# Odd blocks' output in the samples' bank, the samples' softmax over blocks 14 to 17, keys two blocks ahead, and one of three sample-key products on VectorE

## The chip, the cores and the metric

The kernel runs on one core of one Trainium2 chip. The metric is the device time of one launch in microseconds (us); lower is better. "Before" is the kernel without the change, "after" the kernel with it. Engines: TensorE (PE, with its weight loads PEld), VectorE (DVE), ScalarE (ACT), GpSimd (POOL), and SyncE (SP), which here only issues DMAs.

## The reference, cut to what matters

One inference step of one hybrid decoder layer, for a prompt of 2048 tokens and for 8 samples of 4 new tokens each, all fp32:

```
z = rmsnorm(x) @ w_in            -> recurrence input, gate, q, k, v
A: causal conv, RG-LRU recurrence, * gelu(gate)
B: for (window, dilation) in ((128, 1), (512, 4), (2048, 16)):
       lse_p, o_p = attention over the last window/dilation + 1 keys at that dilation
   out = sum_p softmax_p(lse_p) * o_p
x = x + concat[A, B] @ w_out
x = x + (gelu(causal_dwconv3(h @ w_gate)) * (h @ w_up)) @ w_down,  h = rmsnorm(x)
```

The prompt's attention works in bands of 128 queries against the band's own and the previous 128 keys. The samples attend to a cache of 2048 past keys and values each, of which the three patterns pick 9 groups of 128, and to their own new tokens. There are 8 heads of 64.

## The kernel before, in words

The kernel has four stages on one core: the input projection with the recurrence (to about 540 us in the profile), attention (541 to 983 us), the output projection, and the feed-forward part. The change touches attention only. All engines run programs written out by hand, each in its own order; semaphores are the only links between them.

Attention is a sequence of 48 blocks of 128 queries. Blocks 0 to 15 are the dilation-4 pattern (`order` 0), 16 to 31 the dilation-16 pattern (`order` 1), 32 to 47 the dense one (`order` 2). Within an order a block has k = idx // 4 and n = idx % 4 (relative to the order). In order 0 the blocks n = 1 to 3 have 256 keys (`prev`), n = 0 has 128; in order 1 all have 128. Every block has four steps t, two heads each.

For each step: TensorE makes the scores in PSUM bank t (`scores`, L2150); VectorE adds the mask and finds the row's extreme (`mask_max`, L1427, two instructions a step); ScalarE takes the exponential (`exps`, L876); TensorE transposes the probabilities into bank 4 or 5 (`turn`, L2162); ScalarE (even t) or VectorE (odd t, `turned`, L1438) copies them to SBUF; TensorE multiplies by the values into bank 6 (`values`, L2174 and L2175). At the end of the block VectorE copies 16 statistics (L1575) and then the block's output from bank 6 to `ob` (L1576), and signals `o_out`; `values` of the next block waits for it. Scores run three steps ahead of values, masks three, exponentials two, transposes one, so that an engine's work within block u belongs partly to block u+1.

Before a block can be scored, its keys are gathered into `keys_row` by GpSimd (`copy_keys`, L1990) one block ahead, and its queries into `qp` by ScalarE (L751) or, for blocks of order 1, by VectorE (`copy_q`, L1472).

Alongside run the samples. In blocks 0 to 15 one unit of past keys (a sequence pair's half of the channels, `past`, 1152 KB) and the matching queries (`qb`, 512 KB) are loaded per block by SP, into two alternating buffers. GpSimd multiplies keys by queries in three instructions of 128x1024 elements (L2004, and L2006 twice, in place), and signals `sk_prod` after each. VectorE sums each product over a head (L1483, three `tensor_reduce` instructions): products 0 and 1 at t = 2 and 3 of the block, product 2 at t = 0 of the next one, and then signals `past_used`, which lets SP load the unit after next. GpSimd's product 0 of a block waits for `sk_step`, the first reduction of the block before.

After 8 units half of the samples' scores are complete, and `sample_step` turns them into probabilities in bank 7: new keys' scores and transposes on TensorE, mask, minimum, scaling on VectorE (L1510 to L1523), the exponential on ScalarE (L939), transposes back, copies by ScalarE. This is done within block 12 for the first half and within block 16 for the second. In blocks 16 to 31 the past values are loaded in the same way, `spread_out` lays out the probabilities on VectorE, and `sample_values` on TensorE (L2236) multiplies, at the end of each block.

SP issues in a fixed order per block u: load the values of u+1 (L493, after all products of u-1), load `past` (L496) and `qb` (L499) for u+1 (after `past_used` of u-1), then store `ob` (L523, after `o_out` of u).

Of the kernel before, what the change touches and what calls it, by code (L numbers as in the profile page):

```python
# [30 lines left out]
P = 128  # L31
# [93 lines left out]
def build(nc, a, o):  # L125
    with ExitStack() as ctx:
# [271 lines left out]
        def softmax_of(b):  # L398

            return None if b.n else {(0, 3): 0, (1, 0): 1}.get((b.order, b.k))  # L400
# [285 lines left out]
        def _(e):  # L686
# [216 lines left out]
            def body(cur, nxt):  # L903
                y = cur.idx - 32
                if sequences_done(cur) is not None:
                    sample_rows(sequences_done(cur))
                if nxt and nxt.order != 1:

                    if cur.idx > 0:
                        e.wait_ge(qk_done, 4 * cur.idx)  # L910
                    copy_q(nxt)
                for t in range(4):
                    b, i = ahead_by(cur, nxt, t, 2)
                    if b:
# [4 lines left out]
                    if softmax_of(cur) is not None:  # L919
                        sample_step(softmax_of(cur), t)  # L920
# [10 lines left out]
            def sample_step(g, t):  # L931
                mine = slice(P * g, P * g + P)
                if t == 0:

                    e.wait_ge(new_scored, g + 1)
                    e.activation(turned_s[0:SMP, 3, mine], bank[7][0:SMP, 3 * P:], ACT.Copy).then_inc(st_copied, 1)
                if t == 2:
                    e.wait_ge(sm_step, 7 * g + 3)
                    e.activation(smp_p[:], smp_p[:], ACT.Exp, bias=smp_m[:, 2:3], scale=-1.0, accum_out=smp_m[:, 3:4]).then_inc(sm_exp, 1)  # L939
                if t == 3:  # L940

                    e.wait_ge(p_turned, g + 1)
                    e.activation(turned_s[:, 0:3, mine], bank[7][:, 0:3 * P].rearrange("p (k c) -> p k c", k=3), ACT.Copy)
                    e.activation(turned_s[0:SMP, 3, mine], bank[7][0:SMP, 3 * P:], ACT.Copy).then_inc(pt_copied, 1)
# [289 lines left out]
        def _(e):  # L1234
# [240 lines left out]
            def sample_keys(b, t):  # L1475
# [10 lines left out]
                if t == 2:  # L1486
# [12 lines left out]
            def sample_step(g, t):  # L1499
                def step(ins, n):  # L1500
                    ins.then_inc(sm_step, 1)
                    e.wait_ge(sm_step, 7 * g + n)

                if t == 1:

                    e.wait_ge(st_turned, g + 1)
                    e.wait_ge(smp_loaded, 48)
                    if g:
                        e.wait_ge(p_turned, g)
                    e.tensor_tensor_reduce(smp_p[:, 0:3 * P], bank[7][:, 0:3 * P], past_mask[:], 1.0, POS, ALU.add, ALU.min,  # L1510
                                           smp_m[:, 0:1]).then_inc(sm_step, 1)
                    new = bank[7][:, 3 * P:3 * P + SMP].rearrange("p (o k) -> p o k", o=1).broadcast_to([P, 3, SMP])
                    step(e.tensor_tensor_reduce(smp_p[:, 3 * P:].rearrange("p (o k) -> p o k", o=3), new, new_mask[:, g], 1.0, POS,
                                                ALU.add, ALU.min, smp_m[:, 1:2]), 2)
                    step(e.tensor_tensor(smp_m[:, 2:3], smp_m[:, 0:1], smp_m[:, 1:2], ALU.min), 3)
                if t == 2:

                    e.wait_ge(sm_exp, g + 1)
                    step(e.reciprocal(smp_m[:, 3:4], smp_m[:, 3:4]), 4)
                    step(e.tensor_scalar(smp_p[:], smp_p[:], smp_m[:, 3:4], None, ALU.mult), 5)  # L1520
                    new = [smp_p[:, 3 * P + SMP * i:3 * P + SMP * (i + 1)] for i in range(3)]
                    step(e.tensor_tensor(new[1], new[1], new[2], ALU.add), 6)
                    e.tensor_tensor(new[0], new[0], new[1], ALU.add).then_inc(sm_step, 1)  # L1523

            def spread_out(b):
# [4 lines left out]
                if softmax_of(b) == 1:  # L1530
                    e.wait_ge(pt_copied, 2)
                    e.wait_ge(spread_zeroed, 2)
# [6 lines left out]
                e.tensor_copy(to[0:SMP, 32 + 2 * SS * 40:], turned_s[0:SMP, 3, mine]).then_inc(spread_ready, 1)  # L1539

            def body(cur, nxt):
# [5 lines left out]
                for t in range(4):  # L1547
# [6 lines left out]
                    if softmax_of(cur) is not None:  # L1554
                        sample_step(softmax_of(cur), t)
                    if cur.order == 1 and cur.n % 2 == 0 and t == 3:
                        spread_out(cur)
                    if t == 0 and cur.order < 2 and 0 < cur.idx <= 16:
                        sample_keys(BLOCKS[cur.idx - 1], 4)
                    if cur.order == 0 and t >= 2:  # L1560
# [8 lines left out]
                e.wait_ge(pv_done, 4 * cur.idx + 4)  # L1569
                if cur.order < 2 or y < 2:  # L1570
                    e.wait_ge(os_stored[par], 16 * (2 * cur.turn + cur.n // 2))
                else:
                    e.wait_ge(y_turned, y - 1)
                if cur.order < 2:
                    e.tensor_copy(ob[par][:, D_ATT:].rearrange("p (s h) -> p s h", s=2), st[:, cur.n])  # L1575
                e.tensor_copy(ob[par][:, 0:D_ATT], bank[6][:]).then_inc(o_out, 1)  # L1576
# [292 lines left out]
        def _(e):  # L1869
# [116 lines left out]
            def copy_keys(b):  # L1986

                if b.idx:
                    e.wait_ge(qk_done, 4 * b.idx - 4)
# [26 lines left out]
            e.wait_ge(smp_q_ready, 1)  # L2016
            attention(body)
# [51 lines left out]
        def _(e):  # L2069
# [95 lines left out]
            def values(b, t):  # L2165
                u = 4 * b.idx + t
                e.wait_ge(pt_ready[t % 2], u // 2 + 1)
                if t == 0:
                    e.wait_ge(vb_loaded[b.n], 16 * b.turn + 16)
                    e.wait_ge(o_out, b.idx)  # L2170
                for hd in range(2):
                    h = slice((2 * t + hd) * HD, (2 * t + hd + 1) * HD)
                    if b.prev:
                        e.matmul(bank[6][:, h], pt[t % 2][:, hd, 0], vb[:, (b.n - 1) % 4, h], start=True, stop=False)  # L2174
                    last = e.matmul(bank[6][:, h], pt[t % 2][:, hd, 1], vb[:, b.n, h], start=not b.prev, stop=True)  # L2175
# [17 lines left out]
            def sample_step(g, i):  # L2193
                mine = slice(P * g, P * g + P)
                if i == 0:
                    e.wait_ge(smp_q_ready, 1)
                    if g:
                        e.wait_ge(pt_copied, g)
                    else:
                        e.wait_ge(q_rows_ready, 1)  # L2200
                    for t in range(JT):
                        last = e.matmul(group(bank[7][0:SMP, 3 * P:])[:, :, 2 * t:2 * t + 2], kT[:, t, 0:SMP],
                                        smp_q[:, t, 16 * g:16 * g + 16, :], start=True, stop=True)
                    last.then_inc(new_scored, 1)
                if i == 1:
                    e.wait_ge(st_copied, g + 1)
                    e.wait_ge(past_used, 8 * g + 8)
                    for p in range(3):
                        e.transpose(bank[7][:, p * P:(p + 1) * P], turned_s[:, p, mine], ident[:])
                    e.transpose(bank[7][:, 3 * P:3 * P + SMP], turned_s[0:SMP, 3, mine], ident[0:SMP, 0:SMP]).then_inc(st_turned, 1)  # L2210
                if i == 3:
                    e.wait_ge(sm_step, 7 * g + 7)
                    for p in range(3):
                        e.transpose(bank[7][:, p * P:(p + 1) * P], smp_p[:, p * P:(p + 1) * P], ident[:])
                    e.transpose(bank[7][0:SMP, 3 * P:], smp_p[:, 3 * P:3 * P + SMP], ident[:]).then_inc(p_turned, 1)
# [32 lines left out]
            def body(cur, nxt):  # L2248
                y = cur.idx - 32
                for t in range(4):  # L2250
                    if softmax_of(cur) is not None:
                        sample_step(softmax_of(cur), t)
# [11 lines left out]
                if cur.order == 1:  # L2264
# [227 lines left out]
```

## Time and profile before

| | us |
|---|---|
| median of 3 runs | 2758.95 (2750.85 to 2759.04) |
| the profiled execution's own time | 2758.7 |
| its span | 2757.0 |
| TensorE busy | 2624.9 (95%) |
| VectorE busy | 2098.2 (76%) |
| ScalarE busy | 1520.6 (55%) |
| GpSimd busy | 476.7 (17%) |
| mean granted TensorE clock | 0.972 |

The span is the time from the first to the last instruction of one profiled execution. The shares are averages over stages with different limits; over the whole span TensorE is nearly full, but in blocks 0 to 15 of the attention no engine is. A row of a timeline gives the start, the duration, the engine, the line, the operation with its tensors and shapes, and, in brackets, how long the engine sat idle before it and what ended that.

### The profile page before, as it was taken

The page shows a single profiled execution, that of the slowest core. Times are in us where ns is not written, and L with a number is a line of the kernel's source. Part 1 is how long each engine was busy: PE and PEld are TensorE (multiplying, and loading weights), DVE is VectorE, ACT ScalarE, POOL GpSimd, SP SyncE. Part 2 cuts the span into 40 slices and gives each one's busy share as a digit, 9 for nine tenths or more (in the row PEclk, how much of TensorE's full clock was granted, in tenths as well). Part 3 has the DMA queues.
Part 4 walks back from the last instruction along what each step waited for, and adds up shares of the span by engine and source line. Part 5 has one row for each costly group of instructions (what it writes and reads, how often), then busy time and mean ns, then how long its engine had stood idle before and what let it go on. Part 6 is the DMA issues. An engine that isn't in the chain of part 4 may idle for free.

```text
span 2757.0 us, 44297 instructions
## 1 busy us (share of the span) xinstructions
PE 2624.9 (95%) x15584; PEld 2552.5 (93%) x15584; DVE 2098.2 (76%) x3894; ACT 1520.6 (55%) x2983; POOL 476.7 (17%) x616
## 2 busy tenths in 40 slices
PE   8999999788899989979999899999999899999998
PEld 7999999777789989979999899999999899999997
DVE  7999998678777758789898888988888735455463
ACT  6766776566567744355555555555555524334241
POOL 2343344487312420000000000000000000000000
PEclk9999999888899999989999999999999999999999
DMA  5344444466574458833432233323433265456432
GB/s 182 120 162 162 133 150 148 134 214 215 183 258 130 119 175 295 301 117 128 151 107 101 95 136 115 109 94 103 177 105 109 98 256 192 169 205 223 164 115 96
DMA packets 192440, 430.43 MB, mean 156 GB/s; under 512 B 20980, under 2 KB 117108, under 8 KB 188132
## 3 DMA queue, kind: packets, MB, share of 16 engines
q1 hardware_dynamic: 145312, 367.55, 39.3%
q10 hardware_dynamic: 44676, 51.62, 5.7%
q0 software_dynamic: 2240, 8.52, 0.8%
q8 instruction: 122, 2.00, 0.3%
q14 instruction: 90, 0.74, 0.1%
HBM read 350.47 MB, written 77.17 MB: 155 GB/s over the span
## 4 chain that ended last, share of the span: by engine, by line
PE 73%; DVE 14%; issue 5%; DMA 4%; ACT 3%; POOL 0%; SPq 0%; ACTq 0%; DVEq 0%; POOLq 0%
PE bank L2339 11%; PE bank L2340 11%; PE bank L2341 11%; PE bank L2072 10%; PE bank L2073 10%; PE bank L2074 10%; PE bank L2150 5%; PE bank L2175 2%; DVE w_lo L1244 2%; PE bank L2162 2%; PE bank L2174 1%; DMA stage<-in_w 1%; DVE d L1407 1%; DVE xT L1252 1%; PE bank L2236 1%
## 5 line engine op out<-in xcount | busy, mean ns | idle before, releaser
L2339 PE MATMUL bank<-b_hi,w_hi 128*128 128x348 f32 x2016 | 654.2, 325 | 32.5 <-ACT u2s L1122 17.6
L2341 PE MATMUL bank<-b_hi,w_lo 128*128 128x348 f32 x2016 | 651.3, 323 | 0.0
L2340 PE MATMUL bank<-b_lo,w_hi 128*128 128x348 f32 x2016 | 651.3, 323 | 0.0
L2339 PEld LDWEIGHTS bank<-b_hi,w_hi 128*128 128x128 f32 x2016 | 382.1, 190 | 35.4 <-issue 30.9
L2340 PEld LDWEIGHTS bank<-b_lo,w_hi 128*128 128x128 f32 x2016 | 381.8, 189 | 0.2 <-issue 0.2
L2341 PEld LDWEIGHTS bank<-b_hi,w_lo 128*128 128x128 f32 x2016 | 381.6, 189 | 0.0
L2072 PE MATMUL bank<-ff_hi,w_hi 128*128 128x416 f32 x960 | 340.4, 355 | 7.2 <-DVE ff_lo L1786 7.2
L2073 PE MATMUL bank<-ff_lo,w_hi 128*128 128x416 f32 x960 | 337.3, 351 | 0.0
L2074 PE MATMUL bank<-ff_hi,w_lo 128*128 128x416 f32 x960 | 335.4, 349 | 0.0
L1153 ACT ACTIVATE w_hi<-stage 128x1024 fp32r<-128x1024 f32 x120 | 126.9, 1057 | 338.1 <-PE bank L2074 308.4
L2072 PE MATMUL bank<-h_hi,w_hi 128*128 128x416 f32 x800 | 288.1, 360 | 19.3 <-DVE h_lo L1257 19.3
L1791 DVE TENSOR_TENSOR w_lo<-stage,w_hi 128x1024 fp32r<-128x1024 f32 x120 | 147.0, 1226 | 202.7 <-ACT w_hi L1153 202.6
L2074 PE MATMUL bank<-h_hi,w_lo 128*128 128x416 f32 x800 | 285.7, 357 | 0.0
L2073 PE MATMUL bank<-h_lo,w_hi 128*128 128x416 f32 x800 | 283.1, 354 | 0.0
L1036 ACT ACTIVATE w_hi<-s_sum 128x512 fp32r<-128x512 f32 x288 | 181.0, 630 | 176.4 <-PE bank L2341 168.8
L1641 DVE TENSOR_TENSOR w_lo<-s_sum,w_hi 128x512 fp32r<-128x512 f32 x288 | 197.6, 688 | 47.6 <-ACT w_hi L1036 39.1
L1036 ACT ACTIVATE w_hi<-stage 128x512 fp32r<-128x512 f32 x216 | 136.2, 632 | 171.0 <-PE bank L2341 164.3
L1244 DVE TENSOR_TENSOR w_lo<-stage,w_hi 128x1024 fp32r<-128x1024 f32 x140 | 190.5, 1361 | 37.7 <-ACT w_hi L692 37.3
L876 ACT ACTIVATE pm<-pm,st 128x256 f32<-128x256 f32 (+1 forms) x384 | 173.1, 452 | 57.3 <-DVE st L1427 48.8
L1427 DVE CUSTOM_DVE_ANT_0 pm<-bank,band 128x256 f32<-128x256 f32 (+1 forms) x384 | 124.6, 362 | 99.9 <-PE bank L2150 99.3
L2072 PEld LDWEIGHTS bank<-ff_hi,w_hi 128*128 128x128 f32 x960 | 180.4, 188 | 10.7 <-issue 8.5
L2074 PEld LDWEIGHTS bank<-ff_hi,w_lo 128*128 128x128 f32 x960 | 180.7, 188 | 2.8
(281 smaller groups left out, 5454.0 us busy)
## 6 DMA issues: line engine op xcount, KB each, us to landing
stage<-in_w SPq DMA_DIRECT2D x404, 512.0 KB, 3.4
past<-in_past SPq DMA_DIRECT2D x32, 1152.0 KB, 6.3
ff_in<-gated_rows SPq DMA_DIRECT2D x15, 1664.0 KB, 9.3
gated_rows<-ucb SPq DMA_DIRECT2D x72, 174.0 KB, 1.9
vb<-out_v SPq DMA_DIRECT2D x48, 256.0 KB, 3.1
attention_rows<-ob SPq DMA_DIRECT2D x32, 264.0 KB, 2.1
oc<-attention_rows SPq DMA_DIRECT2D x16, 528.0 KB, 4.0
hp<-normed_rows SPq DMA_DIRECT2D x3, 2784.0 KB, 12.8
```

Source lines behind the costliest of these rows:

```text
L876: ins = e.activation(v, v, ACT.Exp, bias=st[:, b.n, 0, 2 * t + hd:2 * t + hd + 1], scale=-1.0, accum_out=st[:, b.n, 1, 2 * t + hd:2 * t + ...
L1036: e.activation(half(w_hi, q), raw_weight(i, k), ACT.Copy).then_inc(hi_ready, 1)
L1244: e.tensor_tensor(w_lo[s][:], stage[s % STAGE][:], w_hi[s][:].bitcast(F32), ALU.subtract).then_inc(lo_ready, 1)
L1641: e.tensor_tensor(half(w_lo, q), raw_weight(i, k), half(w_hi, q).bitcast(F32), ALU.subtract).then_inc(lo_ready, 1)
L1791: e.tensor_tensor(w_lo[s][:], stage[s][:], w_hi[s][:].bitcast(F32), ALU.subtract).then_inc(lo_ready, 1)
L2072: e.matmul(out, w_hi[s][:, k], hi, start=start, stop=False)
L2073: e.matmul(out, w_hi[s][:, k], lo, start=False, stop=False)
L2074: return e.matmul(out, w_lo[s][:, k], hi, start=False, stop=stop)
L2150: last = e.matmul(bank[t][:, 2 * P * (hd + 1) - n:2 * P * (hd + 1)], qp[b.n % 2][:, t, hd], keys, start=True, stop=True)
L2339: e.matmul(out, hi, b_hi[j][:, kb], start=begins and kb == 0, stop=False, skip_group_check=True)
L2340: e.matmul(out, hi, b_lo[j][:, kb], start=False, stop=False, skip_group_check=True)
L2341: last = e.matmul(out, lo, b_hi[j][:, kb], start=False, stop=kb == KH - 1, skip_group_check=True)
```

## The change

Five things, all in the attention stage:

- The output of the odd blocks below 14 is accumulated in bank 7, which the samples use only later; the other blocks stay in bank 6. `values` of block b waits for the output copy of block b-2 instead of b-1 in blocks 1 to 14. Where a block and the next have different banks, VectorE copies the output at t = 0 of the next block, after that block's mask and its copy of transposed probabilities, instead of at the end of its own.
- The samples' softmax steps are spread: blocks 14 and 15 for the first half, 16 and 17 for the second. The sample values of block 16 are multiplied at the end of block 17, with those of 17.
- GpSimd gathers keys two blocks ahead, behind its products instead of ahead of them.
- Of the three sample-key products, product 2 moves to VectorE, at t = 0 of the block; products 0 and 1 stay on GpSimd. GpSimd's product 0 waits for `past_used` (all three reductions of the block before) instead of the first one.
- VectorE's reductions move: product 2's at t = 1 of the same block, 0's at t = 2, 1's at t = 3. In block 0 all four steps stand after the block's own work.

```diff
+        def out_bank(b):
+            return 7 if b.idx < 14 and b.idx % 2 else 6
+        def bank_free(b):
+            return b.idx if b.idx > 14 else max(b.idx - 1, 0)
+        def copied_later(cur, nxt):
+            return nxt is not None and out_bank(cur) != out_bank(nxt)
+        SOFTMAX_AT = {"new": {(14, 1): 0, (16, 0): 1}, "turn": {(14, 2): 0, (16, 2): 1}, "exp": {(14, 3): 0, (16, 3): 1},
+                      "scale": {(15, 0): 0, (17, 0): 1}, "back": {(15, 2): 0, (17, 2): 1}}
...
 VectorE, sample_keys(b, t):
+                if t == 0:
+                    e.wait_ge(past_loaded[b.n % 2], 8 * (u - b.n % 2) + 16)
+                    e.wait_ge(qb_loaded[b.n % 2], 8 * (u - b.n % 2) + 16)
+                    e.tensor_tensor(dst[2], dst[2], qb[b.n % 2][:], ALU.mult).then_inc(sk_step, 1)
+                if t == 1:
+                    e.wait_ge(sk_step, u + 1)
+                    summed(2)
...
-                    e.wait_ge(sk_prod, 3 * u + 1)
-                    summed(0).then_inc(sk_step, 1)
+                if t == 2:
+                    e.wait_ge(sk_prod, 2 * u + 1)
+                    summed(0)
                 if t == 3:
-                    e.wait_ge(sk_prod, 3 * u + 2)
-                    summed(1)
-                if t == 4:
-                    e.wait_ge(sk_prod, 3 * u + 3)
-                    summed(2).then_inc(past_used, 1)
+                    e.wait_ge(sk_prod, 2 * u + 2)
+                    summed(1).then_inc(past_used, 1)
...
 VectorE, body(cur, nxt), at t = 0:
+                    if t == 0 and late:
+                        copy_out(late.pop())
...
-                    if cur.order == 0 and t >= 2:
+                    if cur.order == 0 and cur.idx > 0:
                         sample_keys(cur, t)
...
+                if copied_later(cur, nxt):
+                    late.append(cur)
                 else:
+                    copy_out(cur)
+                if cur.idx == 0:
+                    for t in range(4):
+                        sample_keys(cur, t)
...
 GpSimd, body(cur, nxt):
-                if nxt and nxt.order < 2:
-                    copy_keys(nxt)
...
                     if cur.idx > 0:
-                        e.wait_ge(sk_step, cur.idx)
+                        e.wait_ge(past_used, cur.idx)
                     e.tensor_tensor(dst[0], keys[:, 0:1].broadcast_to([P, SS, D_ATT // 2]), qb[cur.n % 2][:], ALU.mult).then_inc(sk_prod, 1)
-                    for p in (1, 2):
-                        e.tensor_tensor(dst[p], dst[p], qb[cur.n % 2][:], ALU.mult).then_inc(sk_prod, 1)
+                    e.tensor_tensor(dst[1], dst[1], qb[cur.n % 2][:], ALU.mult).then_inc(sk_prod, 1)
+                if cur.idx + 2 < 32:
+                    copy_keys(BLOCKS[cur.idx + 2])
...
 TensorE, values(b, t):
-                    e.wait_ge(o_out, b.idx)
+                    if bank_free(b):
+                        e.wait_ge(o_out, bank_free(b))
+                    if b.idx == 1:
+                        e.wait_ge(q_rows_ready, 1)
+                out = bank[out_bank(b)]
...
 TensorE, body(cur, nxt):
-                if cur.order == 1:
+                if cur.idx == 17:
+                    e.wait_ge(pt_copied, 2)
+                    sample_values(blk(cur.order, cur.k, 0))
+                if cur.order == 1 and cur.idx != 16:
                     sample_values(cur)
```

## Rows read from the trace of the kernel before

**Rows 1.** Windows view: each engine's busy time, clock and DMA, blocks 0 to 15.

```profile
core 0: us, PE busy (x) PEld busy (x) DVE busy (x) ACT busy (x) POOL busy (x), PEclk, DMA share, GB/s
562.00:724.00 162.00, 138.68 (x908) 125.97 (x909) 134.56 (x360) 107.59 (x307) 122.65 (x63) 0.89 0.63 205
```

**Rows 2.** Timeline of VectorE through body 6.

```profile
614.61 0.68 DVE L1576 COPY ob<-bank 128x512 f32<-128x512 f32 x1
615.21 0.41 DVE L1427 CUSTOM_DVE_ANT_0 pm<-bank,band 128x256 f32<-128x256 f32 x1
...
615.89 0.68 DVE L1438 COPY pt<-bank 128x512 f32<-128x512 f32 x1
616.49 1.20 DVE L1483 TENSOR_REDUCE turned_s<-past 128x16 f32<-128x1024 f32 x1
...
619.66 0.42 DVE L1427 CUSTOM_DVE_ANT_0 pm<-bank,band 128x256 f32<-128x256 f32 x1 [1.28 <-PE bank L2150]
...
623.90 0.16 DVE L1575 COPY ob<-st 128x16 f32<-128x16 f32 x1
623.97 0.68 DVE L1576 COPY ob<-bank 128x512 f32<-128x512 f32 x1
```

**Rows 3.** Timeline of TensorE around block 5's start and in block 6.

```profile
601.62 0.56 PE L2174 MATMUL bank<-vb,pt 128*128 128x64 f32 x2 [2.73 <-DVE ob L1576]
...
603.25 2.02 PE L2150 MATMUL bank<-keys_row,qp 128*128 128x256 f32 x4
...
616.34 1.08 PE L2150 MATMUL bank<-keys_row,qp 128*128 128x256 f32 x4
...
618.54 1.08 PE L2150 MATMUL bank<-keys_row,qp 128*128 128x256 f32 x4
```

**Rows 4.** Timeline of VectorE: block ends (L1576) and one L1472 pair.

```profile
562.12 0.68 DVE L1576 COPY ob<-bank 128x512 f32<-128x512 f32 x1
...
700.02 0.68 DVE L1576 COPY ob<-bank 128x512 f32<-128x512 f32 x1
...
710.63 3.25 DVE L1472 COPY qp<-qT 64x512 f32<-64x512 f32 x2
...
723.18 0.68 DVE L1576 COPY ob<-bank 128x512 f32<-128x512 f32 x1
...
745.97 0.68 DVE L1576 COPY ob<-bank 128x512 f32<-128x512 f32 x1
...
759.21 0.68 DVE L1576 COPY ob<-bank 128x512 f32<-128x512 f32 x1
```

**Rows 5.** Timeline of GpSimd: keys copy, product 0, products 1 and 2.

```profile
600.77 1.11 POOL L1990 COPY keys_row<-kT 128x512 f32<-128x512 f32 x1
...
612.30 2.36 POOL L2004 TENSOR_TENSOR prod<-past,qb 128x1024 f32<-128x1024 f32 x1 [2.42 <-DMA qb<-query_rows]
...
678.59 4.65 POOL L2006 TENSOR_TENSOR past<-past,qb 128x1024 f32<-128x1024 f32 x2
```

**Rows 6.** Source view of L1244: durations in ns, min/median/max.

```profile
L1244 DVE TENSOR_TENSOR w_lo<-stage,w_hi x140: 1174/1219/3620, 11.1 to 1168.7; 128x1024 fp32r<-128x1024 f32 x140
```

**Rows 7.** Timeline of VectorE beside GpSimd's products.

```profile
613.39 1.30 DVE L1575 COPY ob<-st 128x16 f32<-128x16 f32 x1
...
678.75 2.21 DVE L1515 TENSOR_TENSOR smp_m<-smp_m 128x1 f32<-128x1 f32 x1
```

**Rows 8.** Timeline of SP: the issues of `past` and `qb` in one block.

```profile
627.09 0.33 SPq L496 DMA_DIRECT2D past<-in_past  x1
627.47 0.43 SPq L499 DMA_DIRECT2D qb<-query_rows  x1
```

**Rows 9.** Tile view of `qb`: from issue to landing.

```profile
DMA to landing us min/median/max: 6.7/7.5/10.4
```

**Rows 10.** Timeline of VectorE in the first stage.

```profile
325.52 2.88 DVE L1244 TENSOR_TENSOR w_lo<-stage,w_hi 128x1024 fp32r<-128x1024 f32 x1
```

**Rows 11.** Timeline of GpSimd at the same time.

```profile
326.21 1.09 POOL L1908 TENSOR_TENSOR sh<-sh,rope 128x416 f32<-128x416 f32 x1
```

More of the change, by code:

```diff
@@ L396, in sequences_done, with softmax_at @@
             return NS if b.idx == 32 else None
-        def softmax_of(b):
-            return None if b.n else {(0, 3): 0, (1, 0): 1}.get((b.order, b.k))
+        def out_bank(b):
[6 more added lines that the diff above has]
+                      "scale": {(15, 0): 0, (17, 0): 1}, "back": {(15, 2): 0, (17, 2): 1}}
+        def softmax_at(stage, cur, t):
+            return SOFTMAX_AT[stage].get((cur.idx, t))
         def ahead_by(cur, nxt, t, lag):
@@ L918, in body @@
                         turned(b, i)
-                    if softmax_of(cur) is not None:
-                        sample_step(softmax_of(cur), t)
+                    for stage, do in (("new", sample_new), ("exp", sample_exp), ("back", sample_back)):
+                        if softmax_at(stage, cur, t) is not None:
+                            do(softmax_at(stage, cur, t))
                     if sequences_done(cur) is not None:
@@ L1499, in sample_step @@
[L1499 to L1523, printed above, removed]
@@ new lines, in sample_keys, with sample_mask @@
+                    e.wait_ge(sk_prod, 2 * u + 2)
+                    summed(1).then_inc(past_used, 1)
+            def sample_mask(g):
+                e.wait_ge(st_turned, g + 1)
+                e.wait_ge(smp_loaded, 48)
+                if g:
+                    e.wait_ge(p_turned, g)
+                e.tensor_tensor_reduce(smp_p[:, 0:3 * P], bank[7][:, 0:3 * P], past_mask[:], 1.0, POS, ALU.add, ALU.min,
+                                       smp_m[:, 0:1]).then_inc(sm_step, 1)
+                new = bank[7][:, 3 * P:3 * P + SMP].rearrange("p (o k) -> p o k", o=1).broadcast_to([P, 3, SMP])
+                e.tensor_tensor_reduce(smp_p[:, 3 * P:].rearrange("p (o k) -> p o k", o=3), new, new_mask[:, g], 1.0, POS,
+                                       ALU.add, ALU.min, smp_m[:, 1:2]).then_inc(sm_step, 1)
+                e.wait_ge(sm_step, 7 * g + 2)
+                e.tensor_tensor(smp_m[:, 2:3], smp_m[:, 0:1], smp_m[:, 1:2], ALU.min).then_inc(sm_step, 1)
@@ new lines, in sample_scale @@
+            def sample_scale(g):
+                e.wait_ge(sm_exp, g + 1)
+                e.reciprocal(smp_m[:, 3:4], smp_m[:, 3:4]).then_inc(sm_step, 1)
+                e.wait_ge(sm_step, 7 * g + 4)
+                e.tensor_scalar(smp_p[:], smp_p[:], smp_m[:, 3:4], None, ALU.mult).then_inc(sm_step, 1)
+                e.wait_ge(sm_step, 7 * g + 5)
+                new = [smp_p[:, 3 * P + SMP * i:3 * P + SMP * (i + 1)] for i in range(3)]
+                e.tensor_tensor(new[1], new[1], new[2], ALU.add).then_inc(sm_step, 1)
+                e.wait_ge(sm_step, 7 * g + 6)
+                e.tensor_tensor(new[0], new[0], new[1], ALU.add).then_inc(sm_step, 1)
@@ L1539, in spread_out, with copy_out @@
                 e.tensor_copy(to[0:SMP, 32 + 2 * SS * 40:], turned_s[0:SMP, 3, mine]).then_inc(spread_ready, 1)
+            late = []
+            def copy_out(b):
+                e.wait_ge(pv_done, 4 * b.idx + 4)
+                if b.idx < 34:
+                    e.wait_ge(os_stored[b.n % 2], 16 * (2 * b.turn + b.n // 2))
+                else:
+                    e.wait_ge(y_turned, b.idx - 33)
+                if b.order < 2:
+                    e.tensor_copy(ob[b.n % 2][:, D_ATT:].rearrange("p (s h) -> p s h", s=2), st[:, b.n])
+                e.tensor_copy(ob[b.n % 2][:, 0:D_ATT], bank[out_bank(b)][:]).then_inc(o_out, 1)
             def body(cur, nxt):
@@ L1553, in body @@
                         turned(b, i)
-                    if softmax_of(cur) is not None:
-                        sample_step(softmax_of(cur), t)
+                    for stage, do in (("turn", sample_mask), ("scale", sample_scale)):
+                        if softmax_at(stage, cur, t) is not None:
+                            do(softmax_at(stage, cur, t))
+                    if t == 0 and late:
+                        copy_out(late.pop())
                     if cur.order == 1 and cur.n % 2 == 0 and t == 3:
                         spread_out(cur)
-                    if t == 0 and cur.order < 2 and 0 < cur.idx <= 16:
-                        sample_keys(BLOCKS[cur.idx - 1], 4)
-                    if cur.order == 0 and t >= 2:
+                    if cur.order == 0 and cur.idx > 0:
                         sample_keys(cur, t)
@@ L2016, in _ @@
             e.wait_ge(smp_q_ready, 1)
+            copy_keys(blk(0, 0, 1))
             attention(body)
@@ L2173, in values @@
                     if b.prev:
-                        e.matmul(bank[6][:, h], pt[t % 2][:, hd, 0], vb[:, (b.n - 1) % 4, h], start=True, stop=False)
-                    last = e.matmul(bank[6][:, h], pt[t % 2][:, hd, 1], vb[:, b.n, h], start=not b.prev, stop=True)
+                        e.matmul(out[:, h], pt[t % 2][:, hd, 0], vb[:, (b.n - 1) % 4, h], start=True, stop=False)
+                    last = e.matmul(out[:, h], pt[t % 2][:, hd, 1], vb[:, b.n, h], start=not b.prev, stop=True)
                 last.then_inc(pv_done, 1)
@@ L2190, in group @@
                 return x.rearrange("p (k h) -> p k h", h=HEADS)
-            def sample_step(g, i):
-                mine = slice(P * g, P * g + P)
[L2195 to L2215, printed above, removed]
@@ new lines, in sample_new, with sample_turn @@
+            def sample_new(g):
+                e.wait_ge(smp_q_ready, 1)
+                if g:
+                    e.wait_ge(pt_copied, g)
+                else:
+                    e.wait_ge(o_out, 14)
+                for t in range(JT):
+                    last = e.matmul(group(bank[7][0:SMP, 3 * P:])[:, :, 2 * t:2 * t + 2], kT[:, t, 0:SMP],
+                                    smp_q[:, t, 16 * g:16 * g + 16, :], start=True, stop=True)
+                last.then_inc(new_scored, 1)
+            def sample_turn(g):
+                mine = slice(P * g, P * g + P)
+                e.wait_ge(st_copied, g + 1)
+                e.wait_ge(past_used, 8 * g + 8)
+                for p in range(3):
+                    e.transpose(bank[7][:, p * P:(p + 1) * P], turned_s[:, p, mine], ident[:])
+                e.transpose(bank[7][:, 3 * P:3 * P + SMP], turned_s[0:SMP, 3, mine], ident[0:SMP, 0:SMP]).then_inc(st_turned, 1)
@@ L2217, in sample_values, with sample_back @@
+            def sample_back(g):
+                e.wait_ge(sm_step, 7 * g + 7)
+                for p in range(3):
+                    e.transpose(bank[7][:, p * P:(p + 1) * P], smp_p[:, p * P:(p + 1) * P], ident[:])
+                e.transpose(bank[7][0:SMP, 3 * P:], smp_p[:, 3 * P:3 * P + SMP], ident[:]).then_inc(p_turned, 1)
             def sample_values(b):
@@ L2250, in body @@
                 for t in range(4):
-                    if softmax_of(cur) is not None:
-                        sample_step(softmax_of(cur), t)
+                    for stage, do in (("new", sample_new), ("turn", sample_turn), ("back", sample_back)):
+                        if softmax_at(stage, cur, t) is not None:
+                            do(softmax_at(stage, cur, t))
                     if sequences_done(cur) is not None:
```

39 lines of the change are left out of this document (16 added, 23 removed).

## The prediction

> **Conventions.** "Body u" is VectorE's work from the end of block u-1 to the end of block u; before the change that is from one copy L1576 to the next. Blocks come in fours: n = 0 has no previous keys, so its scores are half as wide. Times are us. Durations are taken start to start within a pair or between neighbours, since a listed duration overlaps its successor by about 0.08.
>
> **What bounds the kernel now.** I read the windows first. While the sample products run, 562 to 724, no engine is full: PE 138.7, VectorE 134.6 and GpSimd 122.7 of 162, at a mean granted clock of 0.89 [rows 1]. So this stage is bound by handshakes, and the other edits touch only its neighbourhood; everything after block 18 and before 540 is left alone. Then the timelines. A plain body takes 9.36 (L1576 at 614.61 and 623.97). VectorE has in it four mask pairs of 0.68, two copies L1438 of 0.60, three reductions of 1.13, and L1575 with L1576, 0.68 together: 8.0, and 1.28 waiting for scores [rows 2]. At n = 0 TensorE waits for the output copy, up to 2.73 before L2174, after which four 256-wide scores take 2.02 instead of 1.08: the engine is then on the lower of its two levels, 1.2 GHz [rows 3]. The thirteen bodies 1 to 13 take 700.02 - 562.12 = 137.9, or 10.6 each; body 14 takes 10.0 (to the L1472 at 710.63, right behind its copy), 15 takes 13.15, and 16 with 17 takes 22.8 [rows 4].
>
> **What the edits remove.** The alternate bank takes away TensorE's waits for the copy (0.35 in plain bodies, 1 to 2.7 at n = 0). GpSimd loses one product of 2.36 a block [rows 5]. Keys two blocks ahead costs one GpSimd copy earlier and nothing later; SP issues the same DMAs in the same order. The softmax of the first group leaves body 12. All of this would help only if VectorE, which serves all of them, had time.
>
> **What they add: VectorE's body.** It gains a two-input product of 1024 elements. The nearest row, a two-input fp32 instruction of that size, has 1.22 listed, about 1.13 start to start [rows 6]. So a plain body is 8.0 + 1.13 = 9.15 without any wait, already level with the 9.36 now. TensorE needs 8.8 at full clock, four steps of 2.20 from one group of scores to the next (616.34 to 618.54 [rows 3]), so neither engine leaves slack.
>
> **The port.** The decisive term is where the product stands. Product 0 of block u on GpSimd now waits for all three reductions of u-1, so it starts at the very beginning of body u, and product 1 follows at once. VectorE reaches L1575 and its own product 1.3 and 2.0 later, while GpSimd is inside these. The trace shows what happens then. L1575, 0.16 alone [rows 2], took 1.30 from 613.39, ending when the GpSimd product that was running ended (612.30 + 2.36). A two-input instruction of ONE element took 2.21 from 678.75, ending with the GpSimd product that began at 678.59 [rows 5, 7]. The reductions, which read one operand, keep 1.21 beside it [rows 2]. So in body u, counted from its start: mask 0.68 and turned copy 0.60 to 1.3; L1575 waits until product 0 ends at 2.4 (wait 1.1); L1576 to 3.1; VectorE's product waits until product 1 ends at 4.8 (wait 1.7), and is done at 6.0; then three masks, three reductions and a turned copy, 6.05, to 12.1. The wait of 2.8 makes 12.1 for n = 1 and 2. For n = 3 three masks are half as wide, 0.8 less: 11.3. For n = 0, work is 0.8 less but half of that is spent in front of a wait: 11.8.
>
> Is the data there in time for GpSimd to begin so early? The loads for u+1 are issued after the copy of u-1, at 3.1 of body u; past some 0.9 later, qb 0.4 behind it (before: 627.09 and 627.47), and qb lands 7.5 later [rows 8, 9]. That is 12.0 into a body of 12.1: just in time. The pattern feeds itself, because a longer body makes the data earlier relative to it.
>
> **The sum.** Bodies 1 to 13: 3 x (12.1 + 12.1 + 11.3 + 11.8) + 12.1 = 154.0 against 137.9: +16.1. Body 0 now ends with a run of product, three reductions and two memsets that no mask interrupts. Against before it holds one product (1.1), one wait for GpSimd's product 1 (about 0.9, an estimate) and one reduction (1.1) more, less about 0.6 by which its masks come earlier: +2.5. Body 14 is 12.1 plus 0.9 of masked sample scores plus its own copy, 0.7: 13.7 against 10.0, +3.7. Body 15 begins with two L1472 copies, which took 3.25 beside GpSimd's products [rows 4] and here about 4.5, and holds the scaling: 14.0, +0.9. Bodies 16 and 17 then run near the plain pair of 13.2 (745.97 to 759.21), with 2 for the sample's masks and scaling, and 1.8 for a clock not yet restored: 17 against 22.8, -5.8. Together +17.4.
>
> One bound is open: when VectorE and GpSimd's next instruction both want the port, who gets it? L1575 got it between two products. But L1244, 1.22 alone, began at 325.52 and took 2.88: it was overtaken by a GpSimd instruction that began 0.69 after it and ended at 327.30 [rows 6, 10, 11]. In the new body the keys copy (1.1, at 600.77 in [rows 5]) stands right behind product 1. Lost always, it costs 13 x 1.1 = 14; never, 0. I take half, +7. Sum: +24.4 on the profiled execution's 2758.7, so 2783; the median of the runs shown is 2758.95, the same within 0.3.
>
> The Trainium skill, SBUF — State Buffer, "Who interferes with whom", says that a VectorE instruction with two SBUF inputs contends with a GpSimd one that reads SBUF, that the pair is held for the whole instruction, and that issue order decides. By that rule VectorE's product would go ahead of the keys copy and the sum is +17.4, 2776; by L1244's row it can lose, +31.5, 2790. That the wait runs to the end of the holder, the trace agrees [rows 5, 7].
>
> **Rivals.**
> - *The lighter GpSimd wins (faster).* The products do not meet: plain bodies are VectorE's 9.2, n = 3 and n = 0 bodies 8.4, since TensorE no longer waits for the copy and its clock stays up. 3 x 35.2 + 9.2 = 114.8 against 137.9: -23.1; with +2.5, bodies 14 and 15 as before, and -5.8, it is -26, 2732. For it: TensorE's waits, all behind the copy in this stage, are as large as 2.73 [rows 3]. Against it: [rows 5, 7], and GpSimd's start at the body's start follows from the semaphore. It decides from the point where VectorE's waits for the port fall under some 0.2 a body. Chance 0.10.
> - *Half of it.* The loads come later than I reckon (qb's landing has a maximum of 10.4 [rows 9]); L1575 is then free, and where VectorE takes the port first at the landing a plain body is 2.9 + 1.13 + 6.05 = 10.1. Thirteen make about 130, -8; with +2.5, +3.7, +0.9, -5.8, the sum is -7: 2752. Chance 0.10.
> - *TensorE's clock.* In the new body TensorE has no turn to do between about 5.4 and 7.9, and another gap of 0.9. It idled 2.73 before the slow scores at 603.25, and that block's copy came at 614.61, 13.0 after TensorE resumed against 9.36 in a plain body: 3.6 more [rows 2, 3]. In a body where TensorE has 3.3 to spare I let a third of that through, 12.1 + 1.3. If each body has such a stretch, 13 x 13.4 = 174, +36; with the +1.3 of the rest +38: 2796. Chance 0.16.
> - *The change doesn't do what it says:* the odd bank buys nothing because TensorE waits for VectorE anyway. That is part of my forecast.
>
> **Chances.** Forecast 0.64 with its own range 2770 to 2798; rivals 0.10, 0.10, 0.16. A change under 0.3%, or 8.3, can't be told from none. Slower by more: 0.62 of the forecast, 0.16: 0.78. Within: 0.06 of the half case and 0.03 of others, 0.09. Faster: 0.13. For 8 in 10 the range holds the forecast, the clock and the half case: 2750 to 2804.
>
> **What would show it.** The VectorE product's mean well over 1.22, near 2.9; L1575 over 1 in most blocks; the copies L1576 12 apart in the sample blocks instead of 9.4 and 13.3 by turns; no TensorE wait for the copy in blocks 1 to 13; GpSimd's product 0 beginning with the third reduction of the block before, not with a landing; copies of blocks 15 to 17 closer. Wrong it is if the product stands at 1.2: then the body is 9.2 and the first rival holds; or if TensorE, not VectorE, has no idle time.

## The result, and the profile after

| | before | after |
|---|---|---|
| median, us | 2758.99 (2750.85 to 2759.06, 4 runs) | 2776.84 (2769.97 to 2779.72, 4 runs) |
| ratio, 95% interval | | 1.0081 [1.006, 1.0103] |
| the profiled execution, us | 2758.7 | 2769.97 (span 2768.3) |

The change makes the kernel 17.9 us slower by the medians; 2783 was forecast. The ratios in this document are estimates of their own, given with their intervals, and not the quotients of the medians (here 1.0065). The profile after is of the quickest of its four executions, 7 below their median, which needs an explanation of its own (below).

The windows view of the sample blocks, to be held against [rows 1]:

```profile
core 0: us, PE busy (x) PEld busy (x) DVE busy (x) ACT busy (x) POOL busy (x), PEclk, DMA share, GB/s
562.00:724.00 162.00, 135.49 (x832) 118.52 (x831) 157.31 (x344) 100.57 (x283) 95.10 (x43) 0.88 0.59 194
```

VectorE is now busy for 157.3 of 162 (134.6 before) and has finished fewer instructions (344 against 360). GpSimd has 95 instead of 123. TensorE's clock is the same, 0.88 against 0.89. VectorE has become the bound, but not by work: 29.4 of its 157.3 are two instructions that wait while they are listed as running (summed up below). Its timeline through body 2, answering to [rows 2]; the product is L1504, the statistics copy L1569, the output copy L1570:

```profile
579.28 1.53 DVE L1569 COPY ob<-st 128x16 f32<-128x16 f32 x1
580.73 0.68 DVE L1570 COPY ob<-bank 128x512 f32<-128x512 f32 x1
581.33 2.85 DVE L1504 TENSOR_TENSOR past<-past,qb 128x1024 f32<-128x1024 f32 x1
584.10 0.41 DVE L1442 CUSTOM_DVE_ANT_0 pm<-bank,band 128x256 f32<-128x256 f32 x1
```

And GpSimd's at the same time: product 0, product 1 and the keys copy.

```profile
578.42 2.36 POOL L2034 TENSOR_TENSOR prod<-past,qb 128x1024 f32<-128x1024 f32 x1 [5.43 <-DMA qb<-query_rows]
580.74 2.35 POOL L2035 TENSOR_TENSOR past<-past,qb 128x1024 f32<-128x1024 f32 x1
583.03 2.10 POOL L2022 COPY keys_row<-kT 128x512 f32<-128x512 f32 x1
```

L1569 ends at 580.8 with product 0. VectorE's product, 1.22 when alone, is still there when product 1 ends at 583.1 and ends 1.1 later, which is its own length; the keys copy behind it is stretched from 1.1 to 2.1, so it waits in turn. The source view over all 16 and 32 instances, in ns, min/median/max:

```profile
L1504 DVE TENSOR_TENSOR past<-past,qb x16: 1220/2846/2981, 560.6 to 733.7; 128x1024 f32<-128x1024 f32 x16
L1569 DVE COPY ob<-st x32: 154/174/2031, 567.3 to 851.6; 128x16 f32<-128x16 f32 x32
```

Summed over blocks 0 to 15, the product lists 18.2 us more than 16 times 1.22, and L1569 11.3 more than 0.16 each. The statistics copy waited before the change too (L1575, 8.5 in sum), but there VectorE had idle time. In the waits view, 566 to 716 (engine and line, what it waited for, us in total, times, longest), VectorE waits for scores before the change:

```profile
DVE pm L1427 <- PE bank L2150: 24.2, 18, 3.1
```

And after it:

```profile
DVE pm L1442 <- PE bank L2182: 2.7, 5, 0.9
```

TensorE's waits for the output copy at the start of a block [rows 3] were these in the same stretch before:

```profile
PE bank L2174 <- DVE ob L1576: 10.9, 11, 2.7
PE bank L2175 <- DVE ob L1576: 5.4, 3, 2.1
```

They are gone, with others in their place:

```profile
PE bank L2194 <- ACT pm L891: 14.5, 11, 2.3
PE bank L2210 <- DVE pt L1453: 8.0, 10, 2.5
PE bank L2236 <- DVE ob L1570: 1.7, 1, 1.7
PE bank L2182 <- ACT qp L766: 1.5, 3, 0.6
```

The transposes (L2194) wait for exponentials whose masks come late, the values (L2210) for VectorE's copy. L2236 is the samples' new keys, which wait once for bank 7. The output copies at the marks of [rows 4]:

```profile
568.58 0.68 DVE L1570 COPY ob<-bank 128x512 f32<-128x512 f32 x1
...
714.70 0.68 DVE L1570 COPY ob<-bank 128x512 f32<-128x512 f32 x1
...
740.19 0.69 DVE L1570 COPY ob<-bank 128x512 f32<-128x512 f32 x1
...
757.77 0.68 DVE L1570 COPY ob<-bank 128x512 f32<-128x512 f32 x1
```

From copy 0 to copy 13 it takes 146.1 instead of 137.9. From block 19 to the end of the attention, both kernels run alike, 13.1 apart; 1.1 of that was there before the attention began. The spans differ by 11.3: the stages behind the attention, which the change does not touch, ran 1.8 quicker in this execution.

### The profile page after: what moved, and what is told of

It reads as the page before. It is cut to its first block, busy times and chain, and to the rows that moved or that the text cites. A ratio compares the mean times of both kernels' runs of the same rounds, so it can differ in the third digit from the quotient of the medians.

```text
span 2768.3 us, 44313 instructions
## 1 busy us (share of the span) xinstructions
PE 2632.0 (95%) x15584; PEld 2554.1 (92%) x15584; DVE 2135.8 (77%) x3910; ACT 1519.2 (55%) x2983; POOL 454.8 (16%) x600
## 4 chain that ended last, share of the span: by engine, by line
PE 72%; DVE 16%; issue 5%; DMA 4%; ACT 3%; SPq 0%; POOL 0%; ACTq 0%; DVEq 0%; POOLq 0%
PE bank L2380 11%; PE bank L2381 11%; PE bank L2382 11%; PE bank L2104 10%; PE bank L2105 10%; PE bank L2106 10%; PE bank L2182 4%; PE bank L2211 2%; DVE w_lo L1259 2%; PE bank L2194 2%; DMA stage<-in_w 1%; PE bank L2210 1%; DVE d L1422 1%; DVE xT L1267 1%; DVE past L1504 1%
## 5 line engine op out<-in xcount | busy, mean ns | idle before, releaser
L1168 ACT ACTIVATE w_hi<-stage 128x1024 fp32r<-128x1024 f32 x120 | 126.9, 1057 | 337.9 <-PE bank L2106 308.0
L1259 DVE TENSOR_TENSOR w_lo<-stage,w_hi 128x1024 fp32r<-128x1024 f32 x140 | 190.8, 1363 | 38.9 <-ACT w_hi L707 38.4
L707 ACT ACTIVATE w_hi<-stage 128x1024 fp32r<-128x1024 f32 x140 | 147.4, 1053 | 67.5 <-PE bank L2106 39.1
```

The source lines that it names most:

```text
L707: e.activation(w_hi[s][:], stage[s % STAGE][:], ACT.Copy).then_inc(hi_ready, 1)
L1259: e.tensor_tensor(w_lo[s][:], stage[s % STAGE][:], w_hi[s][:].bitcast(F32), ALU.subtract).then_inc(lo_ready, 1)
```

## The experiments

All were timed against the kernel before on the same chip, whose median was 2754.1, 2753.9 and 2754.4 in the three groups (a chip for each group). The control is the changed kernel itself; where a version is said to be so many us faster than the change, the control's 2776.5 is meant.

**Control.**

> The changed kernel itself, once more, as the control of this group. All theories: 2770 to 2780. If the spread between its executions comes from how long the blocks stay in the 12 us pattern before landings come late enough to break it, this profile shows blocks 11 to 13 at 12 as well, and a span near 2776.

Measured: 2776.5 (2764.65 to 2778.32), ratio 1.006 [1.0042, 1.0079]; profiled span 2774.8. Its blocks 11 to 13 take 9.9, 12.3 and 12.3 between output copies, where the first profile has 9.9, 9.3 and 9.4. The two profiles differ by 6.6 at block 18's copy, 772.69 against 766.05. In the first, from block 12 on, the data landed so late that VectorE was already past L1569:

```profile
705.20 0.16 DVE L1569 COPY ob<-st 128x16 f32<-128x16 f32 x1
705.27 0.68 DVE L1570 COPY ob<-bank 128x512 f32<-128x512 f32 x1
706.14 1.23 DVE L1504 TENSOR_TENSOR past<-past,qb 128x1024 f32<-128x1024 f32 x1 [0.19 <-DMA qb<-query_rows]
```

The two profiles part at the start of body 12, and by very little. In the first, VectorE's product began 0.03 before the data let GpSimd's product 0 begin; in the control GpSimd was 0.03 ahead. The first profile:

```profile
696.62 1.23 DVE L1504 TENSOR_TENSOR past<-past,qb 128x1024 f32<-128x1024 f32 x1
696.65 3.42 POOL L2034 TENSOR_TENSOR prod<-past,qb 128x1024 f32<-128x1024 f32 x1 [6.16 <-DMA qb<-query_rows]
```

The control:

```profile
695.92 2.35 POOL L2034 TENSOR_TENSOR prod<-past,qb 128x1024 f32<-128x1024 f32 x1 [6.05 <-DMA qb<-query_rows]
695.95 3.40 DVE L1504 TENSOR_TENSOR past<-past,qb 128x1024 f32<-128x1024 f32 x1
```

Where VectorE is first it takes 1.23 and GpSimd's product 3.42 instead of 2.36; where GpSimd is first, VectorE's takes 3.40. So one program has two lengths of a plain block, 12.2 and 9.4, and the landing decides between them.

**All three products on GpSimd again** (the rest of the change kept).

```diff
-                    e.tensor_tensor(dst[2], dst[2], qb[b.n % 2][:], ALU.mult).then_inc(sk_step, 1)     # VectorE
+                    for p in (1, 2):                                                                   # GpSimd
+                        e.tensor_tensor(dst[p], dst[p], qb[cur.n % 2][:], ALU.mult).then_inc(sk_prod, 1)
```

> The changed kernel with all three sample-key products on GpSimd again and the reductions where they stood; banks, softmax places and keys two ahead kept. Port theory (the slowdown is VectorE waiting for GpSimd's products, which the moved product brings): no two-input product on VectorE, plain block 9 to 9.4 us, total 2740 to 2755, faster than the kernel before. Work theory (VectorE's extra 1.2 us a block is the cost, 18 us in all): the same, 2755 to 2760. Rest-of-the-change theory (banks, softmax or keys cost the time): stays at 2770 or more.

The edit also puts back the places of the reductions and GpSimd's wait for the first reduction of the block before.

Measured: 2748.93, ratio 0.9987 [0.9971, 1.0002]. The banks, the softmax places and the keys do not cost the time; whether they gain any can't be told from this. The total is in the port theory's range, its plain block of 9 to 9.4 is not: the blocks take 8.0 to 12.9 between output copies. The statistics copy waits 9.7 in sum here, nearly as in the change, so its waits by themselves are not what the change costs.

**The moved product alone**, in the kernel before.

```diff
+                if t == 0:
+                    e.wait_ge(past_loaded[...]); e.wait_ge(qb_loaded[...])
+                    e.tensor_tensor(dst[2], dst[2], qb[b.n % 2][:], ALU.mult).then_inc(sk_step, 1)
```

> The kernel before with only the moved product (and the order of reductions that it needs, block 0's behind its own work). Port theory: the product on VectorE lists 2.5 to 2.9 us, plain block about 12, total 2775 to 2790. Work theory: product lists 1.22, block about 10.5, total 2770 to 2780. Rest-of-the-change theory: 2755 to 2762.

Measured: 2750.66, ratio 0.9988 [0.9977, 0.9999]. This is a miss for my port theory as I had put it: the moved product by itself costs nothing. The rows show the port's wait all the same, but a small one. The product, L1489 here, and the statistics copy, L1577:

```profile
L1489 DVE TENSOR_TENSOR past<-past,qb x16: 1209/1731/3187, 562.2 to 715.6; 128x1024 f32<-128x1024 f32 x16
L1577 DVE COPY ob<-st x32: 154/162/971, 560.7 to 832.0; 128x16 f32<-128x16 f32 x32
```

With the copies at the end of the block, L1577 runs before product 0 has begun, and VectorE mostly reaches its own product when product 0 is nearly done: a wait of 0.5 (the median; in four blocks it is 1.2 to 2.0, and 9.8 in sum). The new theory: the cost is the moved product together with the late output copy, which brings L1569 into product 0, and by that wait pushes VectorE's product into product 1.

**A one-input instruction of the same size in place of the product.** Sample-key product 2 is left out of the computation.

```diff
-                    e.tensor_tensor(dst[2], dst[2], qb[b.n % 2][:], ALU.mult).then_inc(sk_step, 1)
+                    summed(2).then_inc(sk_step, 1)
```

> The changed kernel with VectorE's two-input product replaced by a reduction of the same 1024 elements (one input, 1.21 us); sample-key product 2 is left out of the computation. Port theory: this instruction is not lengthened, only L1569 (the statistics copy) still waits up to 1.1 us; block about 10.4 instead of 12.2, total 2752 to 2765. Work theory: VectorE's work is the same, so the time stays at 2773 to 2780.

Measured: 2748.80, ratio 0.9982 [0.9968, 0.9997]. VectorE does the same amount of work as in the changed kernel and 28 us are gone: the work theory falls. None of the 48 reductions of `past` is lengthened, whatever GpSimd does:

```profile
L1498 DVE TENSOR_REDUCE turned_s<-past x48: 1202/1216/1222, 558.9 to 715.8; 128x16 f32<-128x1024 f32 x48
```

The total came out below my 2752 to 2765: with blocks of 9.1, data lands after L1569, and that too is free in most of them.

**VectorE's product ahead of GpSimd's.**

```diff
                         e.wait_ge(past_used, cur.idx)
+                        e.wait_ge(sk_step, cur.idx + 1)
                     e.tensor_tensor(dst[0], ...)      # GpSimd's product 0
```

> The changed kernel where GpSimd's product 0 of a block also waits for VectorE's product of the same block, so that the two never meet. Port theory: product lists 1.22, L1569 0.17, plain block 9.2 to 9.6, total 2740 to 2752. Work theory: GpSimd only starts later, nothing gained, 2775 to 2785.

Measured: 2744.82, ratio 0.9965 [0.9954, 0.9976]. GpSimd starts each product 0 later, and the kernel is 32 us faster than the change and faster than the kernel before. The product and the statistics copy:

```profile
L1504 DVE TENSOR_TENSOR past<-past,qb x16: 1215/1221/2385, 560.5 to 706.8; 128x1024 f32<-128x1024 f32 x16
L1569 DVE COPY ob<-st x32: 154/165/1022, 568.4 to 828.3; 128x16 f32<-128x16 f32 x32
```

Most plain blocks take 9.2, which is 8.0 + 1.13 of work and nothing else; in two of them, and at n = 0 (9.7 to 10.2), there is still a wait. The one product that lists 2.4 is block 0's, where GpSimd has no such wait.

**The output copy at the end of its own block** (two banks kept).

```diff
         def copied_later(cur, nxt):
-            return nxt is not None and out_bank(cur) != out_bank(nxt)
+            return False
```

> The changed kernel with the output copied at the end of its own block again; the two banks, the softmax places, the keys two ahead and the moved product stay. Late-copy theory (the late copy puts L1569 into GpSimd's product 0 and so VectorE's product into product 1, and sends the loads 2 us later): the product lists about 1.7, L1569 0.17, plain block 9.7 to 10.5, total 2743 to 2755. Keys theory (the keys copy behind the products is what makes the difference to the kernel before with the moved product alone): stays at 2770 or more.

Measured: 2748.20, ratio 0.9982 [0.9968, 0.9997]. The keys still stand behind the products, so the keys theory falls, and the late copy is shown to be the other half of the cause: the product's median is back at 1742 ns.

**The moved product and the late copy, in the kernel before**, for blocks 0 to 9.

> The kernel before with the moved product and, for blocks 0 to 9, the two banks and the late output copy; softmax places and keys order as before. Late-copy theory: plain blocks 1 to 9 near 12.2, product 2.8, total 2765 to 2775. Keys theory: as the moved product alone, 2748 to 2754.

Measured: 2766.20, ratio 1.0037 [1.0024, 1.0051]; the product lists 2.84 to 2.95 in blocks 1 to 7, and those blocks take 12.2, 12.0, 9.9, 12.4, 12.4, 12.1 and 9.4 between copies. The two edits (with the banks that the late copy needs) bring the pattern back by themselves. It does not last over the whole part where they stand: in blocks 8 and 9 the product lists 1.21 and 1.22 and the blocks take 8.9 and 9.1, which my "blocks 1 to 9 near 12.2" had not allowed for.

**Loads ahead of the late store**, nothing else.

```diff
+                    if behind:
+                        store_out(behind.pop())       # SP: after load_past(nxt), was before load_v(nxt)
+                    if copied_later(cur, nxt):
+                        behind.append(cur)
```

> The changed kernel with SP loading the next unit before it stores the late output, and nothing else. Port theory: with the data there earlier, GpSimd's product 0 starts right with the third reduction and meets L1569 and the product in every block, also at n = 3 where the landing now comes late: blocks 12.1 to 12.3 throughout, 2775 to 2785, no gain or a small loss. Late-loads theory (the late copy costs because the loads go out 2 us later): 2750 to 2760.

Measured: 2779.25 (2779.02 to 2780.08), ratio 1.0094 [1.0078, 1.011]. Earlier data gains nothing: the late-loads theory falls. It even costs a little, 2 to 3 us by the medians against the control (24.9 above its own runs of the kernel before, where the control is 22.7 above), though the two ratios' intervals touch. From copy 0 to copy 13 it takes 152.4, the control 150.4. GpSimd's product 0 now waits for the reduction, not for a landing, in every block:

```profile
624.36 2.36 POOL L2043 TENSOR_TENSOR prod<-past,qb 128x1024 f32<-128x1024 f32 x1 [5.26 <-DVE turned_s L1507]
...
636.33 2.36 POOL L2043 TENSOR_TENSOR prod<-past,qb 128x1024 f32<-128x1024 f32 x1 [5.24 <-DVE turned_s L1507]
...
647.50 2.35 POOL L2043 TENSOR_TENSOR prod<-past,qb 128x1024 f32<-128x1024 f32 x1 [4.46 <-DVE turned_s L1507]
```

Blocks take 11.97, 11.98, 11.16 and 11.71 for n = 1, 2, 3, 0, over and over (I had said 12.1 to 12.3 throughout), and the spread between executions shrinks to 1.1 us, in four executions.

**The statistics copy at the end of its own block**, the output copy late as in the change.

```diff
                 if copied_later(cur, nxt):
+                    stats(cur)                    # and no longer in copy_out, for blocks below 14
                     late.append(cur)
```

> The changed kernel with the 16-column statistics copy at the end of its own block, ahead of GpSimd's product 0; the wide output copy from the bank stays late. Port theory: nothing waits inside product 0 but VectorE's product, which then stands 0.5 to 1.5 us before the product's end instead of in product 1; it lists 1.7 to 2.8, plain block 9.7 to 10.7, total 2748 to 2760. If the wait of the statistics copy were only its own 1.2 us, blocks about 11, total 2763 to 2768.

Measured: 2752.66, ratio 0.9998 [0.9986, 1.001]. Moving an instruction of 16 columns by one place takes 24 us away, twice what its own waits were (11.3 in the first profile, 12.7 in the control). The rest is VectorE's product, which it no longer pushes into product 1: the product now stands in product 0 or ahead of it, with a median of 2002 ns and 15.0 of waits in sum, where the control has 24.7. Together the waits are 21.6 less than in the control, and the span is 22.9 less. Blocks take 9.1 to 11.3.

The versions on record line up by these two waits. Their sum over blocks 0 to 15, and the time from copy 0 to copy 13: loads ahead alone 38.9 and 152.4, control 37.4 and 150.4, first profile of the change 29.4 and 146.1, this version 15.8 and 130.2, VectorE's product first 2.0 and 122.8.

**Both remedies together**: VectorE's product first, loads ahead of the store.

> The changed kernel with VectorE's product ahead of GpSimd's (as e4) and with SP loading the next unit before it stores the late output. If landings still cost time in e4 (blocks of 9.9 to 11 among those of 9.2), total 2736 to 2743, below e4's 2745; if not, the same as e4.

Measured: 2741.56, ratio 0.9941 [0.9922, 0.996]. And once more:

> The best version so far (VectorE's product first, loads ahead of the late store) again, with more rounds: 2738 to 2744, ratio to the kernel before 0.993 to 0.997.

Measured: 2742.23 (2736.26 to 2743.22), ratio 0.9954 [0.994, 0.9968]. The output copies and the product in its profile:

```profile
604.36 0.68 DVE L1579 COPY ob<-bank 128x512 f32<-128x512 f32 x1
604.96 1.21 DVE L1513 TENSOR_TENSOR past<-past,qb 128x1024 f32<-128x1024 f32 x1
613.57 0.68 DVE L1579 COPY ob<-bank 128x512 f32<-128x512 f32 x1
614.17 1.22 DVE L1513 TENSOR_TENSOR past<-past,qb 128x1024 f32<-128x1024 f32 x1
622.77 0.68 DVE L1579 COPY ob<-bank 128x512 f32<-128x512 f32 x1
623.38 1.21 DVE L1513 TENSOR_TENSOR past<-past,qb 128x1024 f32<-128x1024 f32 x1
631.44 0.68 DVE L1579 COPY ob<-bank 128x512 f32<-128x512 f32 x1
```

9.2 a block in an even beat, 8.7 at n = 3. This version beats both kernels, the one before by 12 us and the change by 34. The same edit of SP's order that cost 2 to 3 us on top of the change saves about 3 here, where early data has nothing to collide with. By the ratios that saving is not clear of the noise; in the profiles, copy 0 to copy 13 takes 118.4 instead of 122.8.

## Why the prediction was right, point by point

**The port: right, and in most blocks its place too.** L1569 inside product 0, VectorE's product inside product 1, both until the holder ends, as the rows above show. In the first profile this holds for nine of the blocks 1 to 13; in blocks 4 and 8 VectorE's product stood in product 0, and in blocks 12 and 13 it was first. The forecast body of 12.1, 12.1, 11.3 and 11.8 is what the kernel with early loads does to within 0.15 (11.97, 11.98, 11.16, 11.71).

**The sum.** Bodies 1 to 13 came to +8.2 in the profiled execution instead of +16.1, part of it regained where blocks fell into the short pattern: the n = 3 blocks took 9.4 to 9.9 between copies instead of 11.3, and blocks 12 and 13 took 9.3 and 9.4. In the control it is 150.4, +12.5. Block 0: VectorE began body 1 at 566.03 against 562.72, of which 1.1 was there before attention began, so 2.2 for 2.5. Body 14 took 12.8 for 13.7, block 15 14.7 for 14.0, blocks 16 and 17 17.6 for 17. The shortening of 16 and 17 does not come from the softmax places: the two versions with the moved product and the softmax left where it was take 16.6 and 16.5 for them. Block 18 took 8.28 instead of 6.99, and I had not priced it. It takes 8.3 to 8.9 in every version with the new softmax places and 7.0 in the two without them, so it comes with those places; the double round of sample values at the end of 17 is the likely part of them, not tried by itself.

That the median fell on the forecast so closely is in part luck. In the first profile the terms add up to +12.0 where I had 17.4 without the keys copy (bodies 1 to 13 count 9.4 there, by VectorE's starts instead of the copies). In the control the attention costs 17.9, with bodies 1 to 13 short of the forecast by 3.6, and blocks 15 to 18 over it.

**The landing: right in size, wrong in part of its consequence.** I had the data "just in time". In the change, 13 of GpSimd's 15 waits between 562 and 740 end with `qb`, though in bodies 2 to 11 mostly not long after the reduction: 0.3 to 0.7 where the body behind was one of n = 1 or 2, 0.7 to 1.1 otherwise. My mark, that product 0 begins with the reduction and not with a landing, failed by that much. After a body of n = 3, where VectorE's work is 0.8 shorter, the landing comes too late to catch L1569, and that goes free.

**Mis-sized: who gets the port.** I took half of 14 us for a port lost to the keys copy. It was never lost: the keys copy lists 2.1, having waited, and the product's 2.85 is one wait and one run. Without that +7 the forecast is 2776, and 2776.8 was measured, in part by luck as said.

The rule of the Trainium skill (SBUF — State Buffer, "Who interferes with whom"), that issue order decides, gave 2776, and this trace agrees with it at this place; the row of L1244, which had been overtaken, does not say what happens here.

**Not in my reasoning: the late copy.** I put the cost down to the moved product. The runs show that it takes both edits; the moved product alone costs nothing (2750.66 against 2754.1). The wait is the one that I forecast, but the edit that I blamed makes it only together with another. My own working had it, with the wait of 1.1 at L1575 that the product's arrival in product 1 rests on, but I did not ask what the block would be without it.

**The rivals.** The clock: rejected; it is 0.88 against 0.89 in the stage, and VectorE waits only 2.7 for scores. The lighter GpSimd wins: rejected for this change, and true in kind of the same change once GpSimd waits its turn (2742 to 2745, for the 2732 that I gave it). Half of it: this is what the moved product alone, or the copy at the end, gives (2748 to 2751), and what the changed kernel does in some of its blocks.

## What to carry to other kernels

When work moves from one engine to another that shares a port with it, place it by time, not only by load: write down when the other engine's long instructions run and what the moved one, and every small copy around it, will meet. A 0.16 us copy can wait ten times its own length and cost as much again by what it pushes behind it. Whether such a wait costs anything depends on slack: the kernel before had 8.5 us of them on an engine that also sat idle for 24.2. Read a "busy" engine with care, since 29.4 of VectorE's 157.3 were waiting. One semaphore that makes the long instructions start after the short one can be worth more than the balance of the work.

## What the runs showed of the hardware

- An instruction's cost beside another engine is bistable here: the same program has plain blocks of 12.2 and 9.4 us, and executions from 2765 to 2780. Which engine was first by 0.03 us at the start of body 12 went with 9.3 or 12.3 for the block. With the pattern locked by earlier loads the spread of four executions is 1.1 us.
- Data that lands earlier made the kernel slower by 2 to 3 us (2779.25 against the control's 2776.5, on another chip; 152.4 against 150.4 from copy 0 to copy 13).
- Not every VectorE instruction waits. The 48 reductions of `past` in the one-input version keep to 1202 to 1222 ns, and the change's 48 output copies from the bank to 672 to 693 ns, while the 16-column copy `ob<-st` lists up to 2031 ns.
- A waiting VectorE instruction got in between two GpSimd instructions that follow back to back, in every block looked at here, even with 16 columns. In the first stage of the kernel before, L1244 at 325.52 did not [rows 10, 11]. What tells the two apart stays open.
